# Phase 0's lane copies at the end of the turn in front, the first turn's phases one slot further on, and adaLN parts in halves

## The edit

In the turns of the loop each turn makes the next turn's copies of phase 0 itself, after its own of phase 5 and ahead of dn (turn 1's phase 0 is still copied at the end of turn 0); the last turn stands outside the loop and makes no next copies and no next tokens. In the first turn phases 0, 1, 2 lie in slots 2, 0, 1 in place of 0, 1, 2, so that its phase 5 takes the slot of phase 0 and no longer that of phase 2, and turn 1's phases 0, 1, 2 follow phases 1, 2 and 5 of turn 0; the guessed loads change places to match. SyncE starts each of turn 1's first loads as soon as its own two table entries are read. Parts 1, 3 and 11 of adaLN are loaded in halves. The eight matmuls of shift_diag at the end go ahead of the last scatter, into banks 4 and 5. Left out below are declarations, the waits of the halves on VectorE and TensorE, and layer 1's guessed loads, which move as layer 0's do.

```diff
@@ -220,11 +220,15 @@
+        def slot(i, ph):
+            return (ph + RING - 1) % RING if isinstance(i, int) and i == 0 and ph < RING else ph % RING
         def piece(l, i, ph, at):
             if isinstance(i, int) and i == 0 and RING <= ph < RING + ASIDE[l]:
                 return aside[ph - RING][:, bass.ds(at, PIECE)]
-            return wbuf[:, bass.ds(at + ph % RING * NSUB * PIECE, PIECE)]
+            return wbuf[:, bass.ds(at + slot(i, ph) * NSUB * PIECE, PIECE)]
...
@@ -334,7 +338,8 @@
                 if part in ADA_ALT:
-                    sp.dma_start(ada_alt[part], src).then_inc(ada_alt_landed, 16)
+                    for h in range(2):
+                        sp.dma_start(ada_alt[part][:, 4 * h:4 * h + 4, :], src[:, 4 * h:4 * h + 4, :]).then_inc(ada_alt_landed[h], 16)
                     return
@@ -359,7 +364,7 @@
                 for j in range(NSUB):
-                    sp.dma_start(ring(ph, j), experts_src(l)[ph // 2][j * P:(j + 1) * P,
+                    sp.dma_start(piece(l, 0, ph, j * PIECE), experts_src(l)[ph // 2][j * P:(j + 1) * P,
                                                                      (ph % 2) * PIECE:(ph % 2 + 1) * PIECE]
@@ -402,17 +407,17 @@
             ada_load(3)
-            guess(0, 1)
+            guess(0, 2)
             sp.wait_ge(conv_mm, len(CONV_PE))
             sp.wait_ge(par_mm, 6)
             guess_aside(0, 3, (0, 1, 2))
             ada_load(4)
             sp.wait_ge(ada_used, 2 * 3 + 2)
-            guess(0, 0)
+            guess(0, 1)
             ada_load(5)
             ada_load(6)
             sp.wait_ge(o_mm, DC // 2)
-            guess(0, 2)
+            guess(0, 0)
             sp.wait_ge(ht_mm, 1)
@@ -421,13 +426,15 @@
                 for ph in range(RING + ASIDE[l], PHASES):
-                    sp.wait_ge(m.used[ph - RING], 1)
+                    sp.wait_ge(m.used[(ph + 1) % RING], 1)
                     guess(l, ph)
                 sp.wait_ge(route_ready, l + 1)
+                def entry(col, turn, most, j):
+                    return sp.value_load(tab[0:1, bass.ds(turn * NSUB + (j + TAB + col * NB), 1)], min_val=0, max_val=most)
                 def entries(col, turn, most):
-                    return [sp.value_load(tab[0:1, bass.ds(turn * NSUB + (j + TAB + col * NB), 1)], min_val=0, max_val=most)
-                            for j in range(NSUB)]
+                    return [entry(col, turn, most, j) for j in range(NSUB)]
@@ -438,17 +445,23 @@
-                passes = sp.value_load(tab[0:1, 0:1], min_val=MINP, max_val=MAXP)
-                now = entries(0, 1, NE - 1), entries(5, 1, 1)
-                for ph in range(PHASES):
+                ids, flags = [], []
+                sp.wait_ge(m.used[1], 1)
+                for j in range(NSUB):
+                    ids.append(entry(0, 1, NE - 1, j))
+                    flags.append(entry(5, 1, 1, j))
+                    sp.dma_start(ring(0, j), experts_src(l)[0][bass.ds(ids[j] * P, P), 0:PIECE],
+                                 cond=(flags[j] > 0)).then_inc(m.landed[0], 16)
+                for ph in range(1, PHASES):
                     if ph < RING:
-                        sp.wait_ge(m.used[ph if ph < ASIDE[l] else ph + RING], 1)
+                        sp.wait_ge(m.used[(1, 2, 5)[ph]], 1)
                     else:
                         sp.wait_ge(m.used[ph - RING], 2)
-                    into(ph, now)
+                    into(ph, (ids, flags))
                     if (l, ph) == (0, RING - 1):
                         ada_load(7)
+                passes = sp.value_load(tab[0:1, 0:1], min_val=MINP, max_val=MAXP)
                 with sp.Fori(2, passes) as turn:
...
@@ -698,7 +711,8 @@
-                def turn(i, own=None):
+                def turn(i, own=None, last=False):
                     first = isinstance(i, int) and i == 0
@@ -708,7 +722,7 @@
                     for ph in range(4):
-                        if not first and not (second and ph == 0):
+                        if not first and ph:
                             repeat(ph)
@@ -724,7 +738,10 @@
                     if not first:
+                        following = None if last else own_place(i + 1)
                         repeat(5)
+                        if not last:
+                            copy_lane(i + 1, 0, following)
                     act.wait_ge(m.used[5], i + 1)
@@ -737,10 +754,11 @@
                 own = turn(0)
-                passes = act.value_load(tab[0:1, 0:1], min_val=MINP, max_val=MAXP)
                 turn(1, own)
-                with act.Fori(2, passes) as i:
+                final = act.value_load(tab[0:1, 1:2], min_val=MINP - 1, max_val=MAXP - 1)
+                with act.Fori(2, final) as i:
                     turn(i)
+                turn(final, last=True)
@@ -803,7 +821,7 @@
             act.wait_ge(fin_mm, 1)
-            a.activation(shift_rows[:, :], ps[:, 6:8, :].rearrange("p b n -> p (b n)"), ACT.Copy).then_inc(rows_ready, 1)
+            a.activation(shift_rows[:, :], ps[:, 4:6, :].rearrange("p b n -> p (b n)"), ACT.Copy).then_inc(rows_ready, 1)
             norm_squares(4)
...
@@ -1183,6 +1202,7 @@
                 link(v.tensor_copy(tab[0:1, 0:1], slotsum[0:1, 1:2]))
+                link(v.tensor_scalar(tab[0:1, 1:2], slotsum[0:1, 1:2], 1.0, None, ALU.subtract))
                 link(v.tensor_tensor(values, by_expert(dense[:, 1, :]), ranks, ALU.add))
...
@@ -1274,11 +1293,11 @@
                     v.tensor_copy(piece(l, i, ph, 2 * PIECE), piece(l, i, ph, own[0])).then_inc(m.lane23, 1)
-                    dve.wait_ge(m.lane23, ((i - 1) * PHASES + ph) * 2 + 1)
+                    dve.wait_ge(m.lane23, (i * PHASES + ph) * 2 + 1)
                     dve.nop(nofuse=True)
                     v.tensor_copy(piece(l, i, ph, 3 * PIECE), piece(l, i, ph, own[1])).then_inc(m.lane23, 1)
-                def turn(i, own=None):
+                def turn(i, own=None, last=False):
                     lk = Link(dve, m.link, i * EXPERT_LINKS + n0)
@@ -1289,7 +1308,7 @@
                     if not first:
-                        for ph in range(2 if second else 0, 4):
+                        for ph in range(1, 4):
                             repeat(ph)
@@ -1302,19 +1321,22 @@
                         copy_lanes(1, 0, own)
-                        copy_lanes(1, 1, own)
+                        at = token_places(1)
                         dve.wait_ge(m.tables_mm, 2)
                         link(v.tensor_copy(slotof[:, :, :], ps[:, 5, 0:2 * MAXP].rearrange("p (i n) -> p i n", i=2)))
                         link(v.tensor_scalar(slotof[:, 0, :], slotof[:, 0, :], 1.0, None, ALU.subtract))
                         v.tensor_scalar(scat[:, :], iota[:], slotof[:, 0, 0:1], slotof[:, 1, 0:1],
                                         ALU.is_equal, ALU.mult).then_inc(m.sc, 1)
-                        at = token_places(1)
                         dve.wait_ge(m.xs, 8)
                         expert_tokens(1, at)
                     else:
                         repeat(4)
+                        if not last:
+                            at, following = token_places(i + 1), own_places(i + 1)
                         repeat(5)
-                        expert_tokens(i + 1, token_places(i + 1))
+                        if not last:
+                            expert_tokens(i + 1, at)
+                            copy_lanes(i + 1, 0, following)
                         dve.wait_ge(m.used[5], i + 1)
@@ -1323,8 +1345,10 @@
                 turn(1, turn(0))
-                with dve.Fori(2, passes) as i:
+                final = dve.value_load(tab[0:1, 1:2], min_val=MINP - 1, max_val=MAXP - 1)
+                with dve.Fori(2, final) as i:
                     turn(i)
+                turn(final, last=True)
...
@@ -1663,7 +1687,7 @@
                             pe.wait_ge(m.lane1, (i - 1) * PHASES + ph + 1)
-                            pe.wait_ge(m.lane23, ((i - 1) * PHASES + ph + 1) * 2)
+                            pe.wait_ge(m.lane23, (i * PHASES + ph + 1) * 2)
                         for k in range(4):
@@ -1700,7 +1724,7 @@
                             pe.wait_ge(m.lane1, (i - 1) * PHASES + 5 + h)
-                            pe.wait_ge(m.lane23, ((i - 1) * PHASES + 5 + h) * 2)
+                            pe.wait_ge(m.lane23, (i * PHASES + 5 + h) * 2)
                         if first and h == 0 and part is not None:
@@ -1725,6 +1749,12 @@
                     turn(i)
+                if l == 1:
+                    pe.wait_ge(diag_ready, 2 * DC)
+                    for ch in range(DC):
+                        last = mm(ps[:, 4 + ch // 4, (ch % 4) * P:(ch % 4 + 1) * P], ones[:], shift_diag[:, ch, :],
+                                  start=True, stop=True, **kw)
+                    last.then_inc(fin_mm, 1)
                 pe.wait_ge(m.sc, passes)
@@ -1768,12 +1798,6 @@
-            pe.wait_ge(diag_ready, 2 * DC)
-            for ch in range(DC):
```

(17 more changed lines are left out.)

## The computation

```python
def reference(x, c, ada_w, ada_b, ...):
    c_act = jax.nn.silu(c)
    for i in range(DEPTH):                       # DEPTH = 2
        mod = c_act @ ada_w[i] + ada_b[i]        # ada_w[i]: 1024 x 6144
        sh1, sc1, g1, sh2, sc2, g2 = jnp.split(mod, 6, axis=-1)
        h = modulate(rmsnorm(x, norm1_g[i]), sh1, sc1)
        m = conformer_conv(h, ...) if i % 2 == 0 else rglru_block(h, ...)
        x = x + g1[:, None, :] * m
        h = modulate(rmsnorm(x, norm2_g[i]), sh2, sc2)
        x = x + g2[:, None, :] * hier_moe(h, ...)
    fsh, fsc = jnp.split(c_act @ fin_ada_w + fin_ada_b, 2, axis=-1)
    return modulate(rmsnorm(x, fin_g), fsh, fsc)

# hier_moe: softmax over 4 groups, best group, best 2 of its 8 experts; for the tokens xb of expert e
    hid = jax.nn.silu(xb @ w_gate[e]) * (xb @ w_up[e])     # 1024 x 512 each
    return hid @ w_down[e]                                 # 512 x 1024
```

## Where the time went without the edit

| | us |
|---|---|
| median of 3 runs | 1296.28 (1292.45 to 1299.45) |
| the profiled execution, time | 1295.96 |
| the profiled execution, span | 1294.2 |

### One profiled run, no edit

One profiled execution on the slowest core, in us unless ns is written; L12 is line 12 of the kernel. 1 busy time (PEld: TensorE's weight loads), 2 busy tenths in 40 slices (PEclk: granted clock), 3 DMA queues, 4 the chain that ended last, 5 costly groups with the idle time before them and its releaser, 6 DMA issues.

```text
span 1294.2 us, 17728 instructions
## 1 busy us (share of the span) xinstructions
PE 1000.2 (77%) x6356; PEld 546.0 (42%) x6356; DVE 611.1 (47%) x1039; ACT 365.2 (28%) x406; POOL 52.6 (4%) x81
## 2 busy tenths in 40 slices
PE   5999899766767766786779989997675776668766
PEld 3786786522312312231327878744231221213224
DVE  2684767354424423443442698563353343244443
ACT  2203322413213212332223262313241232232232
POOL 0000200000000000000000630020000000000000
PEclk9999979878968877878899989788797788878889
DMA  9949966998998999989999995977989999999992
GB/s 349 309 174 385 363 260 238 421 418 333 421 422 334 407 423 418 396 331 394 422 416 398 410 372 210 376 289 323 422 329 423 422 399 422 422 422 422 422 422 84
DMA packets 88437, 473.12 MB, mean 366 GB/s; under 512 B 11560, under 2 KB 22344, under 8 KB 41544
## 3 DMA queue, kind: packets, MB, share of 16 engines
q1 hardware_dynamic: 87800, 472.29, 90.3%
q10 hardware_dynamic: 592, 0.23, 0.1%
HBM read 565.82 MB, written 1.05 MB: 438 GB/s over the span
## 4 chain that ended last, share of the span: by engine, by line
DMA 38%; PE 37%; DVE 14%; SPq 5%; issue 2%; ACT 1%; DVEq 1%; ACTq 0%
DMA wbuf<-in_moe_w_up 15%; DMA wbuf<-in_moe_w_down 15%; PE ps L1669 11%; PE ps L1709 7%; PE ps L1488 4%; DVE wbuf L1276 3%; DVE wbuf L1279 3%; DMA wbuf<-in_moe_w_gate 3%; SPq L434 3%; PE ps L1501 2%; DMA adabuf<-in_ada_w 2%; PE ps L1649 2%; SPq L472 2%; DMA wbuf<-in_ada_w 1%; PE ps L1451 1%
## 5 line engine op out<-in xcount | busy, mean ns | idle before, releaser
L1669 PE MATMUL ps<-wbuf,rowsum 128*32 128x512 f32 x2368 | 353.7, 758 | 203.8 <-DVE wbuf L1279 190.3
L699 ACT ACTIVATE wbuf<-wbuf 128x2048 f32 x102 | 194.7, 1911 | 451.5 <-DMA wbuf<-in_moe_w_up 214.7
L1669 PEld LDWEIGHTS ps<-wbuf,rowsum 128*32 128x32 f32 x2368 | 95.6, 152 | 457.5 <-DVE wbuf L1279 221.9
L1276 DVE COPY wbuf<-wbuf 128x2048 f32 x102 | 125.1, 1226 | 335.7 <-DMA wbuf<-in_moe_w_up 182.2
L1709 PE MATMUL ps<-wbuf,V 128*32 128x512 f32 x1152 | 143.7, 647 | 40.5 <-DVE wbuf L1279 40.5
L1279 DVE COPY wbuf<-wbuf 128x2048 f32 x102 | 125.1, 1227 | 15.0 <-DVE wbuf L1276 9.8
L1709 PEld LDWEIGHTS ps<-wbuf,V 128*32 128x32 f32 x1152 | 36.7, 118 | 137.4 <-issue 85.4
L1649 PE MATMUL ps<-sg,V 128*128 128x256 f32 x304 | 73.5, 385 | 2.7 <-DVE V L1321 2.7
L1649 PEld LDWEIGHTS ps<-sg,V 128*128 128x128 f32 x304 | 55.2, 191 | 25.3 <-issue 14.9
L1488 PE MATMUL ps<-side,wbuf 128*128 128x256 f32 x256 | 57.2, 387 | 1.1 <-ACT side L617 1.1
L1488 PEld LDWEIGHTS ps<-side,wbuf 128*128 128x128 f32 x256 | 49.6, 194 | 8.4 <-issue 1.2
(11 more groups left out here) (344 smaller groups left out, 971.7 us busy)
## 6 DMA issues: line engine op xcount, KB each, us to landing
wbuf<-in_moe_w_gate SPq DMA_DIRECT2D x152, 1024.0 KB
wbuf<-in_moe_w_up SPq DMA_DIRECT2D x144, 1024.0 KB
wbuf<-in_moe_w_down SPq DMA_DIRECT2D x144, 1024.0 KB
adabuf<-in_ada_w SPq DMA_DIRECT2D x18, 2048.0 KB, 13.3
wbuf<-in_ada_w SPq DMA_DIRECT2D x3, 4096.0 KB, 19.0
wbuf<-in_cm_w SPq DMA_DIRECT2D x8, 1024.0 KB, 12.5
side<-in_moe_w_up SPq DMA_DIRECT2D x8, 1024.0 KB, 6.6
adabuf<-in_moe_w_down SPq DMA_DIRECT2D x8, 1024.0 KB, 9.3
```

The source lines that it names most:

```text
L699: a.activation(piece(l, i, ph, PIECE), piece(l, i, ph, own), ACT.Copy).then_inc(m.lane1, 1)
L1276: v.tensor_copy(piece(l, i, ph, 2 * PIECE), piece(l, i, ph, own[0])).then_inc(m.lane23, 1)
L1669: last = mm(ps[SLOTS * j:SLOTS * (j + 1), bank, :], xg[:, SLOTS * j:SLOTS * (j + 1), 4 * h + k], piece(l, i, ph, j * PIECE)[:, k * F:(k + ...
```

## Timing with the edit

The edit saved 2.4% of the run time.

The changed kernel takes 1267.65 us (median of 4 runs, 1266.35 to 1268.27); the kernel before, run beside it, 1295.43 us. The ratio is 0.9763, 95% interval 0.9727 to 0.9799: 28 us faster. The profiled execution took 1268.27 us, its span is 1266.5 us.

The account below looks back on a forecast made before the run. Weight loads and the lane copies TensorE waits for set the time; only stretches with a half-idle DMA can pay. The terms 16 + 6 + 2.5 + 2.5 = 27 us, taken as 24, gave 1272 us, range 1257 to 1287.

Parts of the forecast that it names:

- the first term: Loop turn boundaries: phase 0's copies made while phase 5 runs give back about 4 us each, 16 us in all.
- The second term: First turn: phase 5's load waits for phase 0 instead of phase 2; 3 us a layer, 6 in all.
- The third and fourth terms: Start: half the 5.55 us of sums under part 1's second-half transfer, 2.5 us; end: diagonal matmuls and eviction leave tail, 2.5 us.
- The 3 us taken off for losses: Whole kernel: 27 us cut to 24, for gains swallowed where full DMA takes over and the last turn's own code.
- The way it could have come out slower: DVE awaits next phase 0 before scat and dn, holding back 17 turns about 1.1 us each: about 1310 us; slower 0.05.

## Looking back

### Why the forecast of 1272 us was near, and where its terms were off

The time is 1267.65 us where 1272 were forecast, 28 us off the 1295.43 of before where 24 were. The direction and the total were right, the total in part by luck: the largest term was sized too large and the others too small. Put in one after the other, the copies ahead gave 12.7 us where 16 were forecast, the halves and the tail 9.4 where 5 were, and the first turn 8.7 where 6 were.

**The main cause, and the first term (copies ahead, forecast 16 us): the mechanism was right, the size too large.** The largest single part of the gain comes from the copies of phase 0 made while phase 5 still runs. Put back into their own turn, with the rest of the change kept, they cost 12.0 us (1279.62 us); made ahead with nothing else changed, they gave 12.7 us (1285.67 against 1298.35 us). The cause is the DMA at the boundaries and not TensorE's idle time as such: where the loads were starved, the DMA shares rose from between 0.52 and 0.72 before to between 0.91 and 1.01 after, with the copies made ahead and nothing else they rose to between 0.91 and 1.00, and with the copies put back they fell to between 0.52 and 0.72 again. At boundaries where the loads ran at full rate nothing was gained, as the forecast had said: from layer 1's turn 2 to the last turn the changed kernel stays 25 to 26 us ahead. In the traces of the changed kernel and of the run with the copies put back, the expert loops of the two layers differ by 16 us, the forecast's number; the ends differ by 11, since the stretch between the loops was 5 us longer in the changed kernel's trace, with the same code in both. That stretch lies between 193.3 and 201.8 us over the nine traces; why is not settled, and so the copies may be worth somewhat more than the medians say.

A faster TensorE could be a rival cause. In the window behind the first boundary the granted clock is 1.00, the 2.4 GHz level, where it was 0.84 before, and the matmuls of phase 0 now follow those of phase 5 without the 4.57 us of idle time: 32 of them took 3.62 us, and 5.35 us in the run with the copies put back. These lines are the chain of waits of that run and the timeline of the changed kernel, in this order:

```profile
311.22 5.35 PE ps L1689 x32
```

```profile
304.79 3.62 PE L1693 MATMUL ps<-wbuf,rowsum 128*32 128x512 f32 x32
```

The Trainium skill ("Perfetto Trace Analysis", section "Matmul Optimizations") says that the matrix engine scales its power with its use, so that matmuls should run back to back in batches; the two rows agree. But it can hardly carry the gain: with the copies made ahead and nothing else changed, the matmuls of phases 0 to 3 took 353.3 us over the whole kernel against 353.7 before, and the kernel was 12.7 us faster. On top of the rest of the change they took 342.1 us, and 345.1 with the copies put back: 3 us of busy time beside the 12 us.

**The second term (first turn, forecast 3 us a layer, 6 in all): too small, and for an incomplete reason.** The forecast reckoned with one thing, that phase 5's guessed load waits for phase 0 instead of phase 2. That alone is worth little: with the old slots put back the kernel took 1270.16 us, 2.5 more. But with the old slots, the table entries all read first and turn 1's phase 1 copied ahead of its tokens (whose places are then read last), all as before, it took 1276.32 us, 8.7 more, whereas each of the three alone moved the time by 3 us or less (1270.16, 1269.20 and 1266.68 us), and the old slots and the late entries together moved it by 3.0 (1270.63 us). They stand in for one another: the late loads cost little while VectorE had no copies waiting for them ahead of turn 1's tokens, and those copies cost nothing while the loads came early. With both, VectorE stood 7.79 us before copies that nobody needed yet, with turn 1's tokens behind them in its program, and TensorE waited 10.76 us. In the kernel before this wait was 3.51 and 2.95 us in the two layers, so the 8.7 us are what these parts are worth on top of the copies ahead; what they would give to the kernel before, no run shows. The forecast did not look at that order of VectorE's work, nor at the register reads: in the kernel before SyncE read the number of turns and eight table entries, one each 0.55 us, between the routing and turn 1's first load. The chain of waits of the kernel before shows three of the reads and then that load (left out are the gaps, the second half of each read and the other reads):

```profile
853.52 0.26 SPq L429
...
854.07 0.28 SPq L429
...
854.62 0.27 SPq L429
...
858.30 0.34 SPq L434
```

**The third and fourth terms (start 2.5 us, end 2.5 us): right on the rows that they were read from, too small by the runs.** With part 1 in halves the first projection starts 2.3 us earlier (36.57 against 38.89 us); the sums behind the second half's landing are now 16 matmuls in place of 32. At the end, from the last matmul of phase 5 to the end of the span, 21.1 us became 19.1 us. In the chain of waits of the changed kernel the start, and in its timeline the end, read:

```profile
28.80 2.60 PE ps L1475 x16
```

```profile
1247.36 2.05 PE L1755 MATMUL ps<-side,ones 128*128 128x128 f32 x16
...
1249.25 3.62 PE L1673 MATMUL ps<-sg,V 128*128 128x256 f32 x16
1249.45 1.02 ACT L824 ACTIVATE rowsum<-ps 128x1024 f32<-128x1024 f32 x1 [1.35 <-PE ps L1755]
```

The diagonal matmuls now run while dn is evicted, and their own eviction runs under the last scatter. These two rows give 4.3 us. But with the copies ahead and the first turn as before in both, the kernel with the halves and the new tail took 1276.32 us and the one without them 1285.67 us: 9.4 us together (7.9 where each is reckoned against the kernel before beside it). The forecast put nothing on the halves of parts 3 and 11, nor on what an earlier start does behind the first projection; no run takes back one of these alone, so where the rest lies stays open.

**The 3 us taken off for losses.** They were taken off for the full DMA and for the last turn's own code. The steps as measured, 12.7 + 9.4 + 8.7, make 31 us where 28 were measured side by side; those 3 us are no more than the median of the kernel before moved from one group of runs to the next (1295.43 to 1298.35 us). Losses of the first kind are in the traces: behind the four boundaries the changed kernel came 3.2, 6.6, 7.4 and 3.0 us further ahead within one turn, and lost 2.0 us again in layer 0's turn 3 and 2.6 in its turn 9. No run separates a cost of the last turn's code.

**The way it could have come out slower** was that VectorE waits for the next phase 0 before it makes scat and dn and so holds up the scatter, for about 1310 us. The waiting happens: in the changed kernel phase 5 of a turn is over at 337.94 us, but dn is evicted only at 343.99 us, behind copies whose load landed late. It cost nothing here, because TensorE waits for the same copies. Timeline of the changed kernel:

```profile
334.30 3.64 PE L1733 MATMUL ps<-wbuf,V 128*32 128x512 f32 x32 [0.47 <-DVE wbuf L1298]
...
342.52 1.23 DVE L1298 COPY wbuf<-wbuf 128x2048 f32 x1 [0.18 <-DVE wbuf L1295]
...
343.80 2.80 PE L1693 MATMUL ps<-wbuf,rowsum 128*32 128x512 f32 x12 [5.86 <-DVE wbuf L1298]
343.99 0.68 DVE L1343 COPY V<-ps 128x512 f32<-128x512 f32 x1
```

Phase 0 starts as soon as the copies are made; dn is needed only by the scatter behind the next phase 3.

### What to carry to other kernels

In a kernel that is bound by loads nearly everywhere, look for the few windows where the DMA share drops to a half, and ask what frees the buffer that the next load wants: here it was a 4.6 us string of small work between two phases, and moving work that was ready anyway ahead of it filled the gap. The Trainium skill ("Perfetto Trace Analysis", section "Optimization Strategy") puts it as finding the gaps on the bound engine and making the dependencies behind them start sooner; the four windows here agree, and the windows that were full already gave nothing. When several fixes of one spot each test as worthless, take them all back at once before dropping them: here three that cost 3 us or less alone cost 8.7 us together. And test small terms too: the two whose rows agreed with the forecast, 4.3 us, came to 9.4 us between two kernels that differ only by them.

### What the runs showed that was not expected

The matmuls of the experts (32 to a phase) took 3.62 us when the phase followed the one before without a break and 5.35 us behind an idle 5.21 us; over the whole kernel TensorE's busy time fell from 1000.2 to 990.7 us with the same 6356 matmuls, and the mean granted clock of the execution rose from 0.867 to 0.882. This does not come from the copies ahead: with them put back the busy time was 988.1 us and the clock 0.878. Reading one table entry into a register took SyncE 0.55 us, so that nine reads ahead of a load delayed it by about 5 us (from 852.95 us to 858.30 us in layer 1). The stretch between the two expert loops, from the end of layer 0's last turn to the end of layer 1's first, took anything from 193.3 to 201.8 us in nine traces (198.5 us in the kernel before).
